# Attention reordered within its groups: six tiles ahead of the first transposes, logits at key blocks 0, 2, 3, 4, normalisations at 1, 3, 5, 6

## The chip, the cores and the metric

The kernel runs on the 8 cores of one Trainium2 chip. Each core has a matrix engine (TensorE, "PE" in the profile; "PEld" is its weight load), a vector engine (VectorE, "DVE"), a scalar engine (ScalarE, "ACT"), GpSimd ("POOL") and a queue engine (SyncE, "SP") that issues most of its DMAs. The metric is the device time of one execution in microseconds (us), that of the slowest of the eight cores.

## The reference

Two transformer blocks over 1024 tokens of width 1024, in float32. The part that the change touches is the sparse attention of the first block, and the gates and branches computed beside it:

```python
def dsa_attention(q, qi, wi, c, ki):            # per block of 128 queries
    s = jnp.einsum('bqhd,bkd->bqhk', qib, ki)
    score = jnp.einsum('bqhk,bqh->bqk', jax.nn.relu(s), wb)
    score = jnp.where(causal, score, -jnp.inf)
    _, sel = lax.top_k(score, k_top)            # 256 keys of each query
    logits = jnp.einsum('bqhd,bqkd->bqhk', qb, c_sel) * ATTN_SCALE
    p = jax.nn.softmax(jnp.where(valid, logits, -jnp.inf), axis=-1)
    return jnp.einsum('bqhk,bqkd->bqhd', p, c_sel)
...
g = jax.nn.sigmoid(g_raw + b_gate).reshape(B, L, N_BRANCH, D_MODEL)
m = g[:, :, 0] * y_a + g[:, :, 1] * y_b + g[:, :, 2] * y_c   # pool, attention, convolution
h = h + m @ w_o
```

A gated MLP follows, and a second block with spatial gating, a sliding window and a memory.

## The kernel before

**Work of a core.** A core computes 256 query tokens in two blocks of 128 (b = 0, 1) against 912 and 1040 keys. Nothing is sent between cores. Each product is done as three matmuls of a high and a low part (`three`, L595): high x high, low x high, high x low.

**Weights.** They come as 179 panels of up to 128 x 1024 values (512 KB), in a fixed order. SP loads panel after panel into one of four raw places (L527), ACT casts the high part (L1018, `high`; `prepare` and `ahead` say how far ahead of use), and POOL (L2051), or for some panels DVE (L1408), subtracts to get the low part. High and low parts lie in a ring of four places, and two more during the search. A raw place is loaded again when its last panel's low part is done; a ring place is cast into again when the tile that used it is done.

**Tiles.** A tile is one projection: 24 matmuls of 256 columns into one of eight PSUM banks, read out by ACT or DVE. PE waits with a tile until the bank's last one has been read.

**Search.** The 256th largest score of each row is found bit by bit in 31 steps (L1651 on). DVE counts for the first block (L1657), ACT for the second (L1210); PE does twelve convolution tiles and twelve gate and branch tiles meanwhile. The scores are multiplied by a sign in place first (L1647, `turn_by`) and multiplied back afterwards (L1699). Then `choose` turns the threshold into a mask in eight steps, for the first block ahead of the attention, for the second one step per key block of group 0. Its last step needs the table "unseen", which SP loads ahead of panel ("g2", 6), after PE's last search tile ("wa", 3) (L543).

**Attention.** Four groups g: block g // 2, four heads each. `logits(n)` (head n % 4 of group n // 4) multiplies queries and keys; `mask` (DVE, L1743) adds the mask and takes the maximum; `exp` (ACT, L1225) exponentiates; `probabilities` (DVE, L1758, L1760) normalises. For each key block r of 128 keys, `turn` transposes the four heads' probabilities into bank 0 or 1 (L786, waits for the group's four normalisations), ACT copies the high part (`pt_hi`, L1233), DVE the low part (`pt_lo`, L1765), and `weigh` multiplies with the keys into bank 2. A turn is issued two blocks ahead of its weigh. Groups 0 and 1 have eight key blocks, groups 2 and 3 nine. The logits of group g + 1 stand in blocks 0 to 3 of group g, its normalisations in blocks 2 to 5. `tail` is the logits of the last 16 keys, for the second block alone: 24 matmuls of 16 columns, kept in `tail_s`.

**Fillers.** Sixteen tiles, gates ("g2", 4 to 7) and ("g1", 0 to 7) and convolution products ("wc", 0 to 3), are placed among this by hand: three ahead of logits 2 and 3, two behind them, one in each of the key blocks named in `FILL_AT`, the last one behind group 3. All use bank 7. ACT reads the gates (L1188); DVE adds in the convolution tiles (L1609, L1611). Each engine's list follows the same tables, in its own code.

## Time and profile before

| | |
|---|---|
| time, median of 2 runs | 664.56 us (664.25 to 664.87) |
| profiled execution: its own time | 666.1 us |
| profiled execution: span of the slowest core | 664.0 us (cores: 655.7 to 664.0) |
| busy share of the span | PE 92%, DVE 69%, POOL 63%, ACT 58% |
| largest items of the chain that ended last | PE at L595 53%, POOL's low parts at L2051 5%, PE's transposes at L786 2% |

All times in the rows are microseconds from the first instruction of core 5, the slowest of the profiled execution. The granted clock is a share of TensorE's full speed. Matmuls are pipelined, so their starts overlap; a piece of work is read from the start of its first to the start of what follows.

### The profile page before, as it was taken

The page shows a single profiled execution, that of the slowest core. Times are in us where ns is not written, and L with a number is a line of the kernel's source. Part 1 is how long each engine was busy: PE and PEld are TensorE (multiplying, and loading weights), DVE is VectorE, ACT ScalarE, POOL GpSimd, SP SyncE. Part 2 cuts the span into 40 slices and gives each one's busy share as a digit, 9 for nine tenths or more (in the row PEclk, how much of TensorE's full clock was granted, in tenths as well). Part 3 has the DMA queues.
Part 4 walks back from the last instruction along what each step waited for, and adds up shares of the span by engine and source line. Part 5 has one row for each costly group of instructions (what it writes and reads, how often), then busy time and mean ns, then how long its engine had stood idle before and what let it go on. Part 6 is the DMA issues. An engine that isn't in the chain of part 4 may idle for free.

```text
span 664.0 us, 12156 instructions; the slowest of 8 cores (655.7 to 664.0 us)
## 1 busy us (share of the span) xinstructions
PE 612.0 (92%) x4632; PEld 576.6 (87%) x4632; DVE 457.0 (69%) x830; ACT 388.0 (58%) x644; POOL 419.7 (63%) x521
## 2 busy tenths in 40 slices
PE   2989999998999799998999999999999999987895
PEld 1989889898998799876899999999999999976783
DVE  2872999999989689867268766665765344346864
ACT  3873867567896545545465664544544645366762
POOL 1345999987995797410595665654655555764684
PEclk9999999998998899989999999999999999999979
DMA  8723333444554342203255468657864566546630
GB/s 242 253 76 117 96 127 128 155 138 153 159 159 188 96 159 96 65 0 127 65 160 170 148 192 303 190 164 223 302 187 147 164 197 204 167 162 218 213 104 33
DMA packets 29009, 103.69 MB, mean 156 GB/s; under 512 B 3332, under 2 KB 3976, under 8 KB 28824
## 3 DMA queue, kind: packets, MB, share of 16 engines
q1 hardware_dynamic: 28056, 99.72, 46.8%
q10 hardware_dynamic: 896, 3.21, 1.6%
q8 instruction: 37, 0.61, 0.4%
q14 instruction: 20, 0.16, 0.1%
HBM read 102.38 MB, written 0.53 MB: 155 GB/s over the span
## 4 chain that ended last, share of the span: by engine, by line
PE 56%; DVE 8%; POOL 6%; ACT 5%; issue 3%; DMA 1%; POOLq 0%; DVEq 0%; SPq 0%; ACTq 0%
PE ps L595 53%; POOL ring_lo L2051 4%; PE ps L786 2%; POOL more_lo L2051 1%; ACT ring_hi L1018 1%; DMA raw<-in_panels 1%; DVE pt_lo L1765 1%; DVE logit L1760 1%; DVE logit L1743 1%; ACT p L1358 0%; ACT more_hi L1018 0%; POOL early_lo L2051 0%; DVE vn_s L1975 0%; POOL x_tok L2061 0%; DVE acc_f L1885 0%
## 5 line engine op out<-in xcount | busy, mean ns | idle before, releaser
L2051 POOL TENSOR_TENSOR ring_lo<-raw,ring_hi 128x256 fp32r<-128x256 f32 (+1 forms) x376 | 313.5, 869 | 159.4 <-ACT ring_hi L1018 159.4
L1018 ACT CAST ring_hi<-raw 128x1024 fp32r<-128x1024 f32 (+1 forms) x127 | 131.2, 1039 | 36.5 <-PE ps L595 31.5
L595 PE MATMUL ps<-xo_hi,ring_hi 128*128 128x256 f32 (+1 forms) x344 | 101.7, 296 | 8.9 <-POOL ring_lo L2051 8.1
L595 PE MATMUL ps<-hn_hi,ring_hi 128*128 128x256 f32 x352 | 100.1, 284 | 0.0
L595 PE MATMUL ps<-hn_hi,ring_lo 128*128 128x256 f32 x352 | 99.6, 283 | 0.0
L595 PE MATMUL ps<-hn_lo,ring_hi 128*128 128x256 f32 x352 | 99.6, 283 | 0.0
L595 PE MATMUL ps<-xo_hi,ring_lo 128*128 128x256 f32 (+1 forms) x344 | 99.4, 289 | 0.0
L595 PE MATMUL ps<-xo_lo,ring_hi 128*128 128x256 f32 (+1 forms) x344 | 99.4, 289 | 0.0
L2051 POOL TENSOR_TENSOR ring_lo<-raw_more,ring_hi 128x256 fp32r<-128x256 f32 (+1 forms) x72 | 57.4, 829 | 42.4 <-ACT ring_hi L1018 42.4
L595 PEld LDWEIGHTS ps<-xo_hi,ring_hi 128*128 128x128 f32 x344 | 67.4, 196 | 13.5 <-POOL ring_lo L2051 9.7
L595 PEld LDWEIGHTS ps<-hn_hi,ring_hi 128*128 128x128 f32 x352 | 67.6, 192 | 0.8 <-issue 0.8
L595 PEld LDWEIGHTS ps<-hn_lo,ring_hi 128*128 128x128 f32 x352 | 67.6, 192 | 0.2 <-issue 0.2
L595 PEld LDWEIGHTS ps<-hn_hi,ring_lo 128*128 128x128 f32 x352 | 67.6, 192 | 0.0
L595 PEld LDWEIGHTS ps<-xo_lo,ring_hi 128*128 128x128 f32 x344 | 67.3, 196 | 0.2
L595 PEld LDWEIGHTS ps<-xo_hi,ring_lo 128*128 128x128 f32 x344 | 67.5, 196 | 0.0
L595 PE MATMUL ps<-a_hi,ring_hi 128*128 128x256 f32 x176 | 49.8, 283 | 0.0
L595 PE MATMUL ps<-a_lo,ring_hi 128*128 128x256 f32 x176 | 49.8, 283 | 0.0
L595 PE MATMUL ps<-a_hi,ring_lo 128*128 128x256 f32 x176 | 49.8, 283 | 0.0
L1408 DVE TENSOR_TENSOR ring_lo<-raw,ring_hi 128x1024 fp32r<-128x1024 f32 (+1 forms) x33 | 43.0, 1302 | 6.7 <-ACT ring_hi L1018 6.5
L1210 ACT ACTIVATE tested<-score,cand 128x1040 f32<-128x1040 f32 x31 | 36.1, 1165 | 16.9 <-DVE cand L1670 16.4
L1018 ACT CAST ring_hi<-raw_more 128x1024 fp32r<-128x1024 f32 (+1 forms) x33 | 33.3, 1021 | 19.2 <-PE ps L595 14.4
L1657 DVE TENSOR_SCALAR_CACHE_REDUCE tested<-score,cand,rank 128x912 f32<-128x912 f32 x31 | 37.9, 1222 | 1.2 <-DVE br_lo L1576 0.2
(431 smaller groups left out, 1689.5 us busy)
## 6 DMA issues: line engine op xcount, KB each, us to landing
raw<-in_panels SPq DMA_DIRECT2D x137, 512.0 KB, 3.9
raw_more<-in_panels SPq DMA_DIRECT2D x33, 512.0 KB, 4.8
x_rows<-in_x_rot ACTq DMA_DIRECT2D x4, 512.0 KB, 13.0
x_rows<-in_x_rot SPq DMA_DIRECT2D x4, 512.0 KB, 13.5
rows<-in_rows SPq DMA_DIRECT2D x1, 1538.0 KB, 9.1
raw_more<-in_panels SPq DMA_DIRECT2D x4, 384.0 KB, 3.8
raw<-in_panels SPq DMA_DIRECT2D x4, 384.0 KB, 4.1
mem_rows<-in_mem SPq DMA_DIRECT2D x2, 512.0 KB, 4.1
```

What stands on the lines that cost most here:

```text
L595: mm = pe.matmul(out_, a[x], b[y], start=first and i == 0, stop=last and i == 2)
L786: mm = pe.transpose(ps[0:k, n % 2, P * h:P * h + P], logit[:, g % 2, h, P * r:P * r + k], ident[:, :])
L1018: act.copy(w_parts(p)[0], raw_of(p)).then_inc(whi_done, 1)
L1210: act.activation(part(tested, 1), part(score, 1), ACT.Sign, bias=of(cand, 1), accum_out=of(count, 1)).then_inc(lead_done, 1)
L1408: dve.tensor_tensor(lo, raw_of(p), hi, ALU.subtract).then_inc(wlo_dve, 1)
L1657: dve.tensor_scalar(part(tested, 0), part(score, 0), of(cand, 0), of(rank, 0), ALU.is_lt, ALU.add, accum_out=of(count, 0)).then_inc(count_ ...
L1743: o = dve.tensor_tensor_reduce(logit[:, g % 2, h, 0:main], flat(logits_bank(n), main), score[:, SC_AT[b]:SC_AT[b] + main], 1.0, SENT, ALU. ...
L1760: dve.tensor_scalar(logit[:, g % 2, h, 0:nk], logit[:, g % 2, h, 0:nk], inv_sum[:, g % 2, h:h + 1], None, ALU.mult).then_inc(prob_done, 1)
L1765: dve.tensor_tensor(pt_lo[0:k, n % 3, :], ps[0:k, n % 2, :], pt_hi[0:k, n % 3, :], ALU.subtract).then_inc(ptlo_done, 1)
L2051: o = pool.tensor_tensor(lo[:, wide * j:wide * j + wide], src[:, wide * j:wide * j + wide], hi[:, wide * j:wide * j + wide], ALU.subtract)
```

## The change

Six edits, of which the first carries the rest:

1. Five filler tiles stand ahead of logits 2 and 3 and one behind them, six ahead of the first turn instead of five. The tables then give nine key blocks a filler instead of ten, and the logits and normalisations of the next group stand at other blocks.
2. The fillers' banks alternate: three of the six early ones go to banks 0 and 2, so that a tile need not wait until the one before it has been read. `TAIL_BANK` is 1.
3. The tail's matmuls are cut into four pieces of six, one behind each of the early fillers 1 to 4; ACT's copy of them comes after the second exponential.
4. The table "unseen" is loaded ahead of panel ("wc", 0) instead of ("g2", 6), so two panels go ahead of it.
5. ACT casts up to two panels more inside the last three steps of the search.
6. The signed scores have a place of their own, `signed_s`, so that they need not be turned back: two DVE instructions less.

```diff
-FILL_BANK = 7
-FILL_FIRST, FILL_NEXT = 3, 5
-FILL_AT = [(0, r) for r in range(7)] + [(1, 0), (2, 0), (3, 3)]
+FILL_BANK, OTHER_BANKS = 7, {1: 0, 3: 0, 5: 2}
+FILL_FIRST, FILL_NEXT = 5, 6
+FILL_AT = [(0, 0), (0, 2), (0, 4), (0, 6), (0, 7), (1, 0), (1, 6), (2, 0), (2, 7)]
+LOGITS_AT = {0: 0, 2: 1, 3: 2, 4: 3}
+PROB_AT = {1: (0,), 3: (1,), 5: (2,), 6: (3,)}
...
-STEP_BANK, TAIL_BANK = 2, 0
+STEP_BANK, TAIL_BANK = 2, 1
...
+        signed_s = place("signed_s", [P, sum(KEYS)], F32, XROWS + 24 * D)
...
-                    if PANELS[p] == ("g2", 6):
+                    if PANELS[p] == ("wc", 0):
                         sp.wait_ge(lin_full, TILE_AT["wa", 3] + 1)
                         sp.dma_start(unseen[:, :], I["unseen"]).then_inc(mask_load, 16)
...
                         n = FILLERS.index(key)
-                        if n == 0:
-                            has_left(LAST_IN[FILL_BANK])
-                        before = FILLERS[n - 1] if n else None
+                        same = [k for k in FILLERS[:n] if bank_of(k) == bank_of(key)]
+                        before = same[-1] if same else LAST_IN[bank_of(key)]
+                        if bank_of(key) == STEP_BANK:
+                            pe.wait_ge(cand_done, TOP_BIT + 2)
...
-                for key in FILLERS[:FILL_FIRST]:
+                for n, key in enumerate(FILLERS[:FILL_FIRST]):
                     filler(key)
+                    if n == 1:
+                        has_left(LAST_IN[TAIL_BANK])
+                    if n:
+                        tail(2 * n - 2)
+                        tail(2 * n - 1)
...
-                        if g < 3 and r < 4:
-                            logits(4 * (g + 1) + r)
+                        if g < 3 and r in LOGITS_AT:
+                            logits(4 * (g + 1) + LOGITS_AT[r])
                         weigh(g, r)
...
-                    prepare(min(PANEL_AT["cb", 0] + 1 + PACE * i // 10, PANEL_AT["wa", 3] + 2))
+                    prepare(min(PANEL_AT["cb", 0] + 1 + PACE * i // 10, PANEL_AT["wa", 3] + 2 + min(2, max(0, i + 3 - TOP_BIT))))
...
-                act.wait_ge(tail_full, 1)
-                act.copy(tail_s[:, :, :], ps[:, TAIL_BANK, 0:HEADS * META].rearrange("p (h k) -> p h k", h=HEADS)).then_inc(tail_read, 1)
-
                 for key in FILLERS[:FILL_FIRST]:
-                    fill(key, HOME - 2)
+                    fill(key)
...
-                    dve.tensor_scalar(part(score, b), part(score, b), of(turn_by, b), None, ALU.mult).then_inc(signed, 1)
+                    dve.tensor_scalar(part(signed_s, b), part(score, b), of(turn_by, b), None, ALU.mult).then_inc(signed, 1)
...
-                        dve.tensor_scalar(x, x, of(turn_by, b), None, ALU.mult).then_inc(done, 1)
...
-                        if g < 3 and r < 4:
-                            mask(4 * (g + 1) + r)
-                        if g < 3 and 2 <= r < 6:
-                            probabilities(4 * (g + 1) + r - 2)
+                        if g < 3 and r in LOGITS_AT:
+                            mask(4 * (g + 1) + LOGITS_AT[r])
+                        if g < 3:
+                            for h in PROB_AT.get(r, ()):
+                                probabilities(4 * (g + 1) + h)
```

ACT at the end of the search, before: the third last count (`tested`), the gate of tile ("g2", 3), the two last counts, the tail's copy, then the cast (`ring_hi`) of panel ("g2", 6).

```order
L1210 ACTIVATE tested,count<-score,cand 128x1040
L1188 ACTIVATE gate<-ps,half_bias 128x256
L1210 ACTIVATE tested,count<-score,cand 128x1040 x2
L1216 COPY tail_s<-ps 128x128
L1018 CAST ring_hi<-raw 128x1024
```

And in the change, from the same count on:

```order
L1225 ACTIVATE tested,count<-signed_s,cand 128x1040
L1033 CAST ring_hi<-raw 128x1024
L1203 ACTIVATE gate<-ps,half_bias 128x256
L1225 ACTIVATE tested,count<-signed_s,cand 128x1040
L1033 CAST ring_hi<-raw 128x1024
L1225 ACTIVATE tested,count<-signed_s,cand 128x1040
L1203 ACTIVATE gate<-ps,half_bias 128x256
```

The casts of ("g2", 6) and ("g2", 7) have moved ahead of the two last counts, the first of them ahead of the gate of ("g2", 3) too; the tail's copy has gone from here.

PE at key block 1 of group 0, before: the transposes (`logit` through `ident`), logits (`c`, `q`), the product with the keys (`pt`, `ck`) and the first matmul of the next block's tile (`cy`).

```order
L786 MATMUL ps<-ident,logit 128x128 x4
L595 MATMUL ps<-c_hi,q_hi 128x512
L595 MATMUL ps<-c_lo,q_hi 128x512
L595 MATMUL ps<-c_hi,q_lo 128x512
L595 MATMUL ps<-c_hi,q_hi 128x400
L595 MATMUL ps<-c_lo,q_hi 128x400
L595 MATMUL ps<-c_hi,q_lo 128x400
L595 MATMUL ps<-pt_hi,ck_hi 128x512
L595 MATMUL ps<-pt_lo,ck_hi 128x512
L595 MATMUL ps<-pt_hi,ck_lo 128x512
L595 MATMUL ps<-cy_hi,ring_hi 128x256
```

The same block in the change, where it has neither a tile ahead of it nor logits:

```order
L794 MATMUL ps<-ident,logit 128x128 x4
L602 MATMUL ps<-pt_hi,ck_hi 128x512
L602 MATMUL ps<-pt_lo,ck_hi 128x512
L602 MATMUL ps<-pt_hi,ck_lo 128x512
L602 MATMUL ps<-cy_hi,ring_hi 128x256
```

The block's six logits matmuls have moved to block 2, and its tile has moved ahead of the group.

DVE at the same key block of group 0, before: the low part of a transpose (`pt_lo`), a mask (`logit` with its maximum), step 1 of the second block's choice (`theta`, `score`), and the first instruction for the next tile.

```order
L1765 TENSOR_TENSOR pt_lo<-ps,pt_hi 128x512
L1743 ISA logit,row_max<-ps,score 128x912
L1743 ISA row_max 128x1
L1752 TENSOR_SCALAR neg_max<-row_max 128x1
L1698 TENSOR_TENSOR theta<-cand,sign 128x1
L1699 TENSOR_SCALAR score<-score,turn_by 128x1040
L1609 SCALAR_TENSOR_TENSOR gated<-gate,ps 128x512
```

And in the change:

```order
L1779 TENSOR_TENSOR pt_lo<-ps,pt_hi 128x512
L1772 RECIPROCAL inv_sum<-row_sum 128x1
L1774 TENSOR_SCALAR logit<-logit,inv_sum 128x912
L1713 TENSOR_TENSOR theta<-cand,sign 128x1
L1624 SCALAR_TENSOR_TENSOR gated<-gate,ps 128x512
```

The mask has moved to block 2, a normalisation of the next group has come to block 1, and the turning back of the scores is gone.

## Rows read from the trace of the kernel before

**Rows 1.** Windows: length, busy us (instructions) per engine, PE's granted clock, DMA.

```profile
core 5: us, PE busy (x) PEld busy (x) DVE busy (x) ACT busy (x) POOL busy (x), PEclk, DMA share, GB/s
202.00:324.00 122.00, 113.37 (x721) 99.94 (x720) 96.12 (x192) 64.59 (x107) 60.75 (x68) 0.96 0.30 104
...
232.00:266.50 34.50, 34.50 (x251) 32.12 (x249) 31.32 (x51) 17.18 (x27) 29.41 (x34) 1.00 0.36 123
...
285.00:290.00 5.00, 4.52 (x21) 3.87 (x20) 3.57 (x7) 2.60 (x4) 0.00 (x0) 0.67 0.00 0
```

**Rows 2.** Waits of PE from 202 to 324 us: total, times, longest.

```profile
PE ps L595 <- POOL ring_lo L2051: 2.6, 1, 2.6
PE ps L786 <- DVE pt_lo L1765: 2.2, 3, 1.0
PE ps L595 <- DVE pt_lo L1765: 2.1, 4, 1.0
PE ps L595 <- ACT gate L1188: 1.7, 2, 1.0
```

**Rows 3.** Chain of waits: start, length, engine, what, line, instructions.

```profile
202.61 7.68 DMA raw<-in_panels
...
236.59 4.80 PE ps L595 x33
241.38 0.44 PE ps L786 x4
...
271.35 2.09 PE ps L595 x9
...
320.53 0.70 PE ps L595 x3
...
367.40 8.65 PE ps L595 x72
```

**Rows 4.** PE's timeline: start, length, line, operation, in brackets idle time before it.

```profile
204.54 0.17 PE L595 MATMUL ps<-c_hi,q_hi 128*128 128x16 f32 x1
...
207.13 0.37 PE L595 MATMUL ps<-xo_hi,ring_hi 128*128 128x256 f32 x1
...
232.01 1.03 PE L786 MATMUL ps<-ident,logit 128*128 128x128 f32 x8
...
270.70 0.66 PE L786 MATMUL ps<-ident,logit 128*128 128x128 f32 x4 [0.29 <-DVE pt_lo L1765]
...
286.61 1.94 PE L786 MATMUL ps<-ident,logit 128*128 128x128 f32 x8
...
309.29 1.09 PE L786 MATMUL ps<-ident,logit 128*128 128x128 f32 x8
...
323.95 0.38 PE L595 MATMUL ps<-xo_hi,ring_hi 128*128 128x256 f32 x1
```

**Rows 5.** ACT's timeline at the end of the search.

```profile
198.11 1.04 ACT L1018 CAST ring_hi<-raw 128x1024 fp32r<-128x1024 f32 x1
...
204.30 0.46 ACT L1188 ACTIVATE gate<-ps,half_bias 128x256 f32<-128x256 f32 x1
...
206.95 1.17 ACT L1210 ACTIVATE tested<-score,cand 128x1040 f32<-128x1040 f32 x1 [0.65 <-DVE cand L1670]
```

**Rows 6.** DVE's timeline: turning back, masks, normalisation, the end of the second choice.

```profile
209.42 0.69 DVE L1699 TENSOR_SCALAR score<-score,turn_by 128x912 f32<-128x912 f32 x1
...
225.13 1.10 DVE L1743 CUSTOM_DVE_ANT_0 logit<-ps,score 128x912 f32<-128x912 f32 x1
...
230.19 0.84 DVE L1760 TENSOR_SCALAR logit<-logit,inv_sum 128x912 f32<-128x912 f32 x1
...
246.25 1.30 DVE L1699 TENSOR_SCALAR score<-score,turn_by 128x1040 f32<-128x1040 f32 x1
...
267.00 1.65 DVE L1724 SCALAR_TENSOR_TENSOR score<-score,unseen 128x1040 f32<-128x1040 f32 x1
```

**Rows 7.** POOL's timeline: low parts of six panels in the search, three after it.

```profile
187.54 16.81 POOL L2051 TENSOR_TENSOR ring_lo<-raw,ring_hi 128x256 fp32r<-128x256 f32 x24
211.45 13.00 POOL L2051 TENSOR_TENSOR ring_lo<-raw,ring_hi 128x256 fp32r<-128x256 f32 x12 [7.09 <-ACT ring_hi L1018]
```

More of the change, by code:

```diff
@@ L304, in build @@
         unseen = place("unseen", [P, sum(KEYS)], F32, XH + 8 * D)
+        signed_s = place("signed_s", [P, sum(KEYS)], F32, XROWS + 24 * D)
+        assert 24 * D + 4 * sum(KEYS) <= 33 * D
         tested_2 = place("tested_2", [P, KEYS[1]], F32, KI)
@@ L481, in bank_of @@
         def bank_of(key):
-            return FILL_BANK if key in FILLERS else BANK_OF[key]
+            if key in FILLERS:
+                return OTHER_BANKS.get(FILLERS.index(key), FILL_BANK)
+            return BANK_OF[key]
         def x_group(g):
@@ L800, in _, with tail @@
                 logits(1)
-                has_left(LAST_IN[TAIL_BANK])
-                for h in range(HEADS):
+                def tail(h):
                     mm = three(ps[:, TAIL_BANK, META * h:META * h + META], [a[:, h, P:OWN] for a in (q_hi, q_lo)], [a[:, T - META:T] for a in (c_hi, c_lo)], True, True)
-                mm.then_inc(tail_full, 1)
+                    if h == HEADS - 1:
+                        mm.then_inc(tail_full, 1)
                 def filler(key):
@@ L1209, in _ @@
                     act.wait_ge(signed, 2)
-                    act.activation(part(tested, 1), part(score, 1), ACT.Sign, bias=of(cand, 1), accum_out=of(count, 1)).then_inc(lead_done, 1)
-                    prepare(min(PANEL_AT["cb", 0] + 1 + PACE * i // 10, PANEL_AT["wa", 3] + 2))
+                    act.activation(part(tested, 1), part(signed_s, 1), ACT.Sign, bias=of(cand, 1), accum_out=of(count, 1)).then_inc(lead_done, 1)
+                    prepare(min(PANEL_AT["cb", 0] + 1 + PACE * i // 10, PANEL_AT["wa", 3] + 2 + min(2, max(0, i + 3 - TOP_BIT))))
                     for key in beside(2 * i) + beside(2 * i + 1):
                         dense(key)
-                act.wait_ge(tail_full, 1)
-                act.copy(tail_s[:, :, :], ps[:, TAIL_BANK, 0:HEADS * META].rearrange("p (h k) -> p h k", h=HEADS)).then_inc(tail_read, 1)
                 for key in FILLERS[:FILL_FIRST]:
-                    fill(key, HOME - 2)
+                    fill(key)
                 def exp(n):
@@ L1236, in _ @@
                     exp(h)
+                    if h == 1:
+                        act.wait_ge(tail_full, 1)
+                        act.copy(tail_s[:, :, :], ps[:, TAIL_BANK, 0:HEADS * META].rearrange("p (h k) -> p h k", h=HEADS)).then_inc(tail_read, 1)
                     if h == 2:
-                        fill(FILLERS[FILL_FIRST], HOME - 2)
+                        fill(FILLERS[FILL_FIRST])
                 for key in FILLERS[FILL_FIRST + 1:FILL_NEXT]:
@@ L1248, in _ @@
                             prob_high(g, r + 2)
-                        if g < 3 and 1 <= r < 5:
-                            exp(4 * (g + 1) + r - 1)
+                        if g < 3 and r - 1 in LOGITS_AT:
+                            exp(4 * (g + 1) + LOGITS_AT[r - 1])
                     act.wait_ge(pv_step, CH0[g + 1])
@@ L1656, in _ @@
                     dve.wait_ge(cand_done, i + 1)
-                    dve.tensor_scalar(part(tested, 0), part(score, 0), of(cand, 0), of(rank, 0), ALU.is_lt, ALU.add, accum_out=of(count, 0)).then_inc(count_done, 1)
+                    dve.tensor_scalar(part(tested, 0), part(signed_s, 0), of(cand, 0), of(rank, 0), ALU.is_lt, ALU.add, accum_out=of(count, 0)).then_inc(count_done, 1)
                     after = 1 << (bit - 1) if bit else 0
@@ L1688, in choose @@
                         dve.wait_ge(done, 2)
-                        dve.tensor_scalar(tested, x, of(below_cand, 1), of(rank, 1), ALU.is_le, ALU.add, accum_out=of(count, 1)).then_inc(done, 1)
+                        dve.tensor_scalar(tested, part(signed_s, 1), of(below_cand, 1), of(rank, 1), ALU.is_le, ALU.add, accum_out=of(count, 1)).then_inc(done, 1)
                         dve.wait_ge(done, 3)
@@ L1698, in choose @@
                         dve.tensor_tensor(t, of(cand, b), of(sign, b), ALU.mult).then_inc(done, 1)
-                        dve.tensor_scalar(x, x, of(turn_by, b), None, ALU.mult).then_inc(done, 1)
                     if step == 2:
-                        dve.wait_ge(done, at + 2)
+                        dve.wait_ge(done, at + 1)
                         dve.tensor_scalar(tested, x, t, 0.0, ALU.is_gt, ALU.add, accum_out=of(seen, b)).then_inc(done, 1)
@@ L1765, in prob_low @@
                     dve.tensor_tensor(pt_lo[0:k, n % 3, :], ps[0:k, n % 2, :], pt_hi[0:k, n % 3, :], ALU.subtract).then_inc(ptlo_done, 1)
-                for h in range(4):
+                mask(0)
+                mask(1)
+                probabilities(0)
+                for h in (2, 3):
                     mask(h)
-                    if h:
-                        probabilities(h - 1)
+                    probabilities(h - 1)
                 probabilities(3)
```

15 lines of the change are left out of this document (9 added, 6 removed).

## The prediction

> **What bounds the kernel now.** The windows view comes first, to see where the matrix engine (PE) loses time. From 202 to 324 us, from the first logits to the last gate tile, PE is busy 113.4 of 122 us, so 8.6 us are idle, and its granted clock averages 0.96, which is another 0.04 x 122 = 4.9 us of work at half speed [rows 1]. Everything that the diff moves is in this stretch. The waits view then names the idle time: 2.6 us for a weight panel's low part, 1.7 us for two gates read out of PSUM bank 7, 4.3 us for the low part of transposed probabilities [rows 2]. The chain of waits says why the panel is late: the load of panel ("g2", 6) is issued at 202.61, right behind the "unseen" load, and takes 7.68 us [rows 3]. PE's timeline gives the marks that I count from: 24 short tail matmuls fill 204.54 to 207.13, groups 0, 2 and 3 start their transposes at 232.01, 286.61 and 309.29, the third transpose of group 1 is at 270.70, the last gate tile starts at 323.95 [rows 4]. After 324 us nothing is reordered, and PE takes up the panels in the same order, so a gain there should reach the end.
>
> **The costs.** One tile is 8.65/3 = 2.88 us, a transpose step 0.44, a product with the keys ("weigh") 0.70. Logits plus weigh take 2.09 over 1024 keys, and logits plus weigh plus tile 4.80 over 912, so logits over 912 are 4.80 - 0.70 - 2.88 = 1.22 [rows 3].
>
> **The end of the search.** Two panel casts move into the last search iterations on ScalarE (ACT): ("g2", 6) ahead of the gate at 204.30, ("g2", 7) ahead of the last count at 206.95. A cast is 1.04; the last count waits 0.65 for VectorE (DVE) today, which hides part of one [rows 5]. The search ends some 0.7 to 0.9 later. DVE no longer turns the scores back, 0.69 at 209.42 [rows 6], so masking starts as before, within 0.2. If the casts found no slack, 2 x 1.04 - 0.69 = 1.4 would be lost; I keep that for the range. The gate at 204.30 frees bank 7, so the first filler tile waits for it: 204.30 + 1.04 + 0.46 = 205.8 instead of 204.54, a new idle time of 1.3 on PE.
>
> **Up to the first transposes.** PE now does logits(0), logits(1), five tiles with the tails between them, logits(2) and (3), one tile more. The panels of the first two late tiles are loaded before the "unseen" load and cast in the search, so the 7.68 us no longer stand ahead of a tile. Their low parts, like those of the next tiles, come from GpSimd (POOL) at 13.00/3 = 4.33 us a panel in this stretch, and today POOL had stood idle 7.09 us before it [rows 7]. The low part of ("wc", 0) I place at about 216.3, PE wants it at 219.3; with that cover of 3 us gone, PE would wait what is missing. Tiles alternate between banks 7 and 0, so the 1.7 us for gates go. Then logits(2) ends at 204.54 + 1.3 + 5 x 2.88 + 2.59 (tails) + 1.22 = 224.1. From there DVE and ACT have the same work as today: mask of head 2 to the end of the last normalisation, 225.13 to 230.19 + 0.84, that is 5.9 us [rows 6]. The first transposes start at 224.1 + 0.1 + 5.9 = 230.1. PE is ready at 224.1 + 1.22 + 2.88 = 228.2 and idles 1.9. Against 232.01 that is 1.9 earlier, with one tile more done.
>
> **Group 0 is DVE's.** From the first transposes (232.01) to the end of the second block's mask (267.00 + 1.65 = 268.65) it is 36.6 us [rows 4, 6], in which DVE adds in four tiles of the convolution branch, takes eight low parts, masks and normalises four heads and chooses the second block's keys. The changed order has the same instructions in it, less one turn of the scores, 1.30 at 246.25. PE has two tiles fewer in the group, so DVE is the late engine, and its idle time in the stretch (34.50 - 31.32 = 3.18) [rows 1] should go, all of it at best. So the mask ends at 230.1 + 36.6 - 1.3 - 3.2 = 262.2 at best, 265.4 if no idle time goes; I take 262.2, because the waits in it are for PE or for copies that follow PE. From there to the third transpose of group 1 it is 270.70 - 268.65 = 2.05 as now [rows 4]: 264.2. PE waits there nearly 2 us, with tile ("g1", 3) behind it where now it is ("g1", 4).
>
> The 1.30 itself has two prices. On 912 columns the same operation took 0.69 with POOL idle; on 1040 columns 1.30 with POOL busy [rows 6]. The Trainium skill ("SBUF — State Buffer", Who interferes with whom) says that VectorE's two-port operations and GpSimd take turns on a shared port pair, each blocking the other for a whole instruction. By that rule half a microsecond of the 1.30 is waiting that the next two-input operation of DVE would inherit, and the gain would be 0.69 x 1040/912 = 0.8, an estimate, 0.5 less than by the row. No run here shows the operation gone yet.
>
> **Groups 1 to 3 are PE's.** Normalisations leave key blocks 4 and 5, where DVE had three in a row, and come one at a time at blocks 1, 3, 5, 6; logits skip block 1. With two blocks between a transpose and its use, the low parts (0.7 each) should no longer be late. Group 1 from 264.2: four blocks with logits at 2.09 + 0.44 = 2.53, two without at 1.14, one tile, two weighs: 10.1 + 2.3 + 2.9 + 1.4 = 16.7, so group 2 starts at 280.9 (now 286.61), with the same tiles done. Group 2: two transposes 0.9, two tiles 5.8, four blocks of 2.53, three of 1.14, two weighs: 21.6, so group 3 starts at 302.5 (now 309.29), with one tile more done. Group 3 keeps today's course, 323.95 - 309.29 = 14.66, less its tile: 11.8. The last gate tile starts at 314.3 instead of 323.95: 9.65 us earlier. Half-clock stretches of today are in the times compared, so their going is in the sum.
>
> Against that stand the new idle times (1.3, 1.9, about 2). Today the clock fell to its lower level (1.2 GHz) between 285 and 290, right after PE had waited for low parts: mean 0.67 over 5 us, a loss of 0.33 x 5 = 1.65 [rows 1, 2]. I charge half of one such fall, 0.8. The gain is 8.85.
>
> **The sum.** The profiled execution has a span of 664.0 and a time of 666.1; the median of the runs is 664.56, 1.5 below it. So 655.15 of span, and 664.56 - 8.85 = 655.7 as the time to be measured. Over 2%, about what a measurement of this kernel can tell from no change, would be 13.3 us, down to 651.3.
>
> **Rivals.**
> 1. *Most of the loss goes.* The ceiling is 8.6 + 4.9 = 13.5 us, if every idle time and every half-clock stretch goes: 651.0. For it: the late load and the bank are removed by construction. Against it: three new waits are in the sum above. 650.5 to 652, chance 0.07, of which 0.05 is over 2%.
> 2. *Group 0 stays as long as it is and the gaps cost clock.* If DVE's idle 3.2 us are not for PE, and the gaps at 228 and 262 each bring a fall of 1.65 (0.8 charged): 8.85 - 3.2 - 2.5 = 3.15 gained, 661.4. For it: DVE is busy 31.3 of 34.5 us there today, POOL slows its operations, and moving tiles off a group that DVE sets only moves PE's idle time. 658.5 to 662.5, chance 0.18.
> 3. *The search waits for the casts: slower.* ACT runs in order. If panel ("g2", 7) has not landed when its cast comes up, at about 206.8, the last count stands behind the cast, and the search, the masks and the first transposes move one for one. Its load is issued when the low part of ("wa", 3) is done, the fourth of the six panels that POOL converts from 187.54 on, 187.54 + 4 x 2.80 = 198.7 [rows 7], so there are 8 us; today a load that shared the queue with the "unseen" load took 7.68, and here that load comes behind. It costs from a landing after 206.8 on, and decides at 8.85 us beyond that, a load of 17 us: then 665 to 668. Chance 0.04, half of it over 2%.
> 4. *The gain is given back.* If the tiles after 324 us wait for weights, their conversion on POOL (16.81/6 = 2.80 a panel at its quickest) [rows 7] being as long as PE's work on them, PE arrives earlier and waits: 662.5 to 665. Against it: the loads follow the order of use and come earlier with it. Chance 0.05.
>
> **How the numbers follow.** My forecast holds 0.66, from 652 to 658.5: its upper end is the sum with 1.4 for the casts and one more fall of 1.65. Rivals 2, 1 and 4 have 0.18, 0.07 and 0.05, rival 3 has 0.04. The range from 651.5 to 660.5 takes in the forecast, part of rival 1 and most of rival 2. Faster by over 2%: 0.05; within 2%: 0.93; slower: 0.02.
>
> **What would show it.** Right: no wait of PE for a panel's low part between 202 and 230; a wait of about 1.3 before the first filler; first transposes near 230 with ("wc", 1) done; the second block's mask ending near 262; groups 2 and 3 starting near 281 and 302; waits for pt_lo in group 1 and 2 gone; clock at its upper level (2.4 GHz) through group 1. Wrong: a cast of ("g2", 7) that begins late; DVE idle inside group 0, or group 0 still ending after 266; granted clock near 0.67 after the gaps; PE waiting for ring_lo after 315.

## The result, and the profile after

The change takes 659.63 us (median of 11 runs, 657.55 to 661.36); its ratio to the kernel before, measured beside it (median of 10 runs 666.23), is 0.9897, 95% interval 0.9875 to 0.9919. Of 664.56 that is a gain of 6.85 us (5.4 to 8.3); forecast were 8.85, and a time of 655.7. The profiled execution, with 657.55 the quickest of the runs, has a span of 655.4 (cores 650.2 to 655.4; before 655.7 to 664.0). In some executions of any of these kernels one die shows a mean granted clock of 0.83 to 0.97 and takes longer, so the mean spans below leave out dies whose median clock is under 0.975, and a ratio that rests mostly on such runs is not used.

Cores begin their first logits at different times, from 196.8 to 202.1 before (198.6 in the mean) and from 197.2 to 199.2 after (198.4). So all marks from here on are counted from the first logits of their own core, by PE's timeline: 202.05 on core 5 before, 198.89 on core 5 after.

PE's waits in the attention stage after the change, first on core 5, then on core 7, the slowest; total, times, longest:

```profile
PE ps L794 <- DVE pt_lo L1779: 2.4, 2, 1.4
PE ps L794 <- DVE logit L1774: 2.0, 1, 2.0
PE ps L602 <- ACT gate L1203: 1.2, 1, 1.2
...
PE ps L794 <- DVE logit L1774: 2.6, 2, 2.2
PE ps L794 <- DVE pt_lo L1779: 2.4, 2, 1.4
PE ps L602 <- ACT gate L1203: 1.2, 1, 1.2
PE ps L602 <- issue: 0.2, 1, 0.2
```

The wait for a panel's low part and the 1.7 for gates are gone, 4.3 for pt_lo have become 2.4 [rows 2], and two new waits stand there: 1.2 for the gate that frees bank 7, 2.0 or 2.2 ahead of the first transposes. PE's timeline on core 5 has them at their places:

```profile
202.75 0.36 PE L602 MATMUL ps<-xo_hi,ring_hi 128*128 128x256 f32 x1 [1.21 <-ACT gate L1203]
...
227.22 1.09 PE L794 MATMUL ps<-ident,logit 128*128 128x128 f32 x8 [1.97 <-DVE logit L1774]
...
261.36 0.66 PE L794 MATMUL ps<-ident,logit 128*128 128x128 f32 x4 [1.42 <-DVE pt_lo L1779]
...
278.31 1.10 PE L794 MATMUL ps<-ident,logit 128*128 128x128 f32 x8
...
300.08 1.10 PE L794 MATMUL ps<-ident,logit 128*128 128x128 f32 x8
...
311.92 0.38 PE L602 MATMUL ps<-xo_hi,ring_hi 128*128 128x256 f32 x1
```

These are the marks of [rows 4]. Counted from the first logits, with the forecast's times less 202.05:

| core 5 | before | forecast | after |
|---|---|---|---|
| first transposes of group 0 | 29.96 | 28.05 | 28.33 |
| second block's mask ends (DVE) | 66.60 | 60.15 | 60.42 |
| third transpose of group 1 | 68.65 | 62.15 | 62.47 |
| group 2 starts | 84.56 | 78.85 | 79.42 |
| group 3 starts | 107.24 | 100.45 | 101.19 |
| last gate tile starts | 121.90 | 112.25 | 113.03 |
| from there to the core's end | 340.05 | as before | 340.08 |

On core 5 the stage is 8.87 us shorter. Over the eight cores it is 7.2 (121.3 to 114.1). On core 5 PE does the same 721 matmuls in 107.46 us of busy time instead of 113.37, with a granted clock of 1.00 instead of 0.96 [rows 1], and idles 3.1 less. In the mean over the cores the busy time is 4.0 less and the idle time 3.2. By the granted clock of each core's stage (0.96 to 0.99 before; 1.00 on five cores and 0.99 on three after), 3.2 of these 4.0 are stretches at half clock that no longer come. The windows view shows the difference between cores: length, busy time of PE, PEld, DVE, ACT and POOL, then PE's granted clock. First core 5: stage, first transposes to mask end, the 5 us behind the first transposes; then the same three on core 7.

```profile
198.89:311.92 113.03, 107.46 (x721) 95.00 (x719) 94.30 (x190) 64.64 (x107) 60.30 (x68) 1.00 0.34 103
227.22:259.31 32.09, 32.09 (x229) 29.55 (x230) 31.49 (x51) 15.20 (x24) 20.21 (x21) 1.00 0.28 87
227.20:232.20 5.00, 4.98 (x40) 4.85 (x41) 4.90 (x8) 2.56 (x4) 3.44 (x5) 1.00 0.42 131
...
198.68:314.30 115.62, 109.11 (x720) 96.55 (x718) 95.28 (x190) 64.94 (x107) 58.58 (x68) 0.99 0.33 102
227.62:261.70 34.08, 33.67 (x229) 31.09 (x230) 32.29 (x51) 15.19 (x24) 19.05 (x21) 0.95 0.28 84
227.60:232.60 5.00, 4.98 (x30) 4.98 (x31) 4.24 (x6) 2.12 (x3) 2.60 (x4) 0.68 0.47 145
```

Core 7 loses 2.0 us of group 0 (34.08 for 32.09): its clock fell to the lower level (1.2 GHz) right behind the 2.23 us in which PE had waited. Cores 1 and 3 show the same. DVE then waits once for PE's slow tile. DVE's waits in group 0, first core 5 before, then core 7 after:

```profile
DVE gated L1609 <- PE ps L595: 2.5, 2, 1.4
DVE pt_lo L1765 <- ACT pt_hi L1233: 0.9, 2, 0.7
...
DVE gated L1624 <- PE ps L602: 1.2, 1, 1.2
```

On core 5 DVE goes through group 0 without a wait after the change.

The end of the search, ACT on core 5 (against [rows 5]):

```profile
201.21 1.03 ACT L1033 CAST ring_hi<-raw 128x1024 fp32r<-128x1024 f32 x1
202.14 0.47 ACT L1203 ACTIVATE gate<-ps,half_bias 128x256 f32<-128x256 f32 x1
...
203.66 1.03 ACT L1033 CAST ring_hi<-raw 128x1024 fp32r<-128x1024 f32 x1
204.60 1.16 ACT L1225 ACTIVATE tested<-signed_s,cand 128x1040 f32<-128x1040 f32 x1
```

The gate stands behind a cast, and PE's first filler behind the gate; the last instruction of the search starts 7.35 after the first logits, where it was 6.61.

### The profile page after: what moved, and what is told of

It is laid out like the page before. It is cut to its first block, busy times and chain, and to the rows that moved or that the text cites. A ratio compares the mean times of both kernels' runs of the same rounds, so it can differ in the third digit from the quotient of the medians.

```text
span 655.4 us, 12155 instructions; the slowest of 8 cores (650.2 to 655.4 us)
## 1 busy us (share of the span) xinstructions
PE 607.9 (93%) x4632; PEld 572.5 (87%) x4632; DVE 451.5 (69%) x828; ACT 388.5 (59%) x644; POOL 419.5 (64%) x521
## 4 chain that ended last, share of the span: by engine, by line
PE 48%; DVE 9%; POOL 5%; ACT 5%; issue 3%; DMA 2%; POOLq 0%; SPq 0%; DVEq 0%; ACTq 0%
PE ps L602 45%; POOL ring_lo L2068 3%; PE ps L794 2%; DMA raw_more<-in_panels 1%; ACT ring_hi L1033 1%; POOL more_lo L2068 1%; DVE logit L1757 1%; DVE pt_lo L1779 1%; DVE logit L1774 1%; ACT p L1373 0%; ACT tested L1225 0%; ACT more_hi L1033 0%; DVE vn_s L1992 0%; POOL x_tok L2078 0%; DVE prior L1728 0%
## 5 line engine op out<-in xcount | busy, mean ns | idle before, releaser
L602 PE MATMUL ps<-xo_hi,ring_hi 128*128 128x256 f32 (+1 forms) x344 | 99.6, 289 | 3.7 <-POOL ring_lo L2068 2.4
L602 PE MATMUL ps<-xo_lo,ring_hi 128*128 128x256 f32 (+1 forms) x344 | 97.3, 283 | 0.0
L602 PE MATMUL ps<-xo_hi,ring_lo 128*128 128x256 f32 (+1 forms) x344 | 97.2, 283 | 0.0
L602 PEld LDWEIGHTS ps<-xo_hi,ring_hi 128*128 128x128 f32 x344 | 65.2, 190 | 8.3 <-issue 4.5
L602 PEld LDWEIGHTS ps<-xo_lo,ring_hi 128*128 128x128 f32 x344 | 65.2, 190 | 0.2
L602 PEld LDWEIGHTS ps<-xo_hi,ring_lo 128*128 128x128 f32 x344 | 65.2, 190 | 0.0
L1033 ACT CAST ring_hi<-raw_more 128x1024 fp32r<-128x1024 f32 (+1 forms) x33 | 33.4, 1023 | 20.1 <-PE ps L602 14.3
L1225 ACT ACTIVATE tested<-signed_s,cand 128x1040 f32<-128x1040 f32 x31 | 36.1, 1164 | 11.8 <-DVE cand L1685 11.2
L1549 DVE SCALAR_TENSOR_TENSOR score<-relu_s,w_tok,score 128x456 f32<-128x456 f32 (+2 forms) x40 | 35.0, 874 | 5.7 <-ACT relu_s L1154 2.2
```

The source lines that it names most:

```text
L602: mm = pe.matmul(out_, a[x], b[y], start=first and i == 0, stop=last and i == 2)
L1033: act.copy(w_parts(p)[0], raw_of(p)).then_inc(whi_done, 1)
L1225: act.activation(part(tested, 1), part(signed_s, 1), ACT.Sign, bias=of(cand, 1), accum_out=of(count, 1)).then_inc(lead_done, 1)
L1549: dve.scalar_tensor_tensor(out=score[:, a:a + w], in0=relu_s[:, r, 0:w], scalar=w_tok[:, blk, h:h + 1], in1=score[:, a:a + w], op0=ALU.mul ...
```

## The experiments

All kernels in one table: marks from the first logits, means over the eight cores of one profiled execution; the mean span of cores with its standard error over dies; the ratio to the kernel before.

| | first transposes | mask ends | last gate tile | mean span | ratio (95%) |
|---|---|---|---|---|---|
| before | 29.2 | 65.8 | 121.3 | 660.6 ± 0.1 | |
| the change | 28.5 | 61.5 | 114.1 | 654.0 ± 0.2 | 0.990 (0.988 to 0.992) |
| e5, the change again | 28.5 | 61.9 | 114.7 | 654.4 ± 0.2 | 0.989 (0.984 to 0.994) |
| e12, before + edits 4, 5 | 29.2 | 65.8 | 120.7 | 659.9 ± 0.4 | 0.998 (0.995 to 1.002) |
| e2, without 4 and 5 | 35.7 | 68.6 | 121.4 | 661.3 ± 0.3 | 1.000 (0.996 to 1.005) |
| e9, without 5 | 34.5 | 67.2 | 119.8 | 659.4 ± 0.2 | 0.995 (0.992 to 0.997) |
| e10, without 4 | 36.1 | 69.1 | 121.7 | 660.9 ± 0.2 | 0.997 (0.995 to 0.999) |
| e4, one bank | 35.2 | 67.8 | 120.4 | 660.2 ± 0.2 | 0.998 (0.994 to 1.003) |
| e11, bank 2 only | 29.7 | 63.3 | 116.1 | 655.4 ± 0.4 | 0.987 (0.983 to 0.992) |
| e3, old tables | 28.2 | 60.2 | 113.9 | 653.5 ± 0.2 | 0.994 (0.989 to 1.000), not used |
| e8, other fill places | 28.3 | 61.6 | 119.9 | 660.1 ± 0.2 | 0.999 (0.994 to 1.003) |
| e1, turned back | 28.3 | 62.3 | 114.9 | 654.9 ± 0.4 | 0.988 (0.982 to 0.995) |
| e6, four ahead | 26.8 | 60.0 | 112.8 | 653.1 ± 0.3 | none |
| e7, three edits more | 27.6 | 59.3 | 112.7 | 652.6 ± 0.3 | 0.985 (0.979 to 0.990) |

**The load and the casts (edits 4 and 5).** First both undone in the change (e2):

```diff
-                    if PANELS[p] == ("wc", 0):
+                    if PANELS[p] == ("g2", 6):
...
-                    prepare(min(PANEL_AT["cb", 0] + 1 + PACE * i // 10, PANEL_AT["wa", 3] + 2 + min(2, max(0, i + 3 - TOP_BIT))))
+                    prepare(min(PANEL_AT["cb", 0] + 1 + PACE * i // 10, PANEL_AT["wa", 3] + 2))
```

> The change with edits 4 and 5 undone together: the table unseen is loaded ahead of panel (g2, 6) again, and ACT makes no extra cast inside the search. My theory, the late panel would cost its old wait and more, because its successors queue behind it on POOL at 4.33 us each: PE starts the first filler 1.2 earlier, then waits for a low part, some 4 us ahead of the third filler and about 1 ahead of the next two; the first transposes come at 31.5 to 33 after the first logits instead of 28.5, and the last gate tile 3 to 4.5 later than 114.1. The search ends at 6.6 after the first logits instead of 7.3. Rival: DVE sets the first transposes, and the late panel goes into its slack: transposes at 28 to 28.5, last gate tile at 114.

Measured: the whole gain is gone. The wait for the late panel is not 2.6 us as before but up to 7.3 (core 3, waits of PE):

```profile
PE ps L602 <- POOL ring_lo L2068: 7.3, 1, 7.3
```

The direction was as expected, the size (first transposes 7.2 later) twice what I had worked out. The low part comes at about the same time as before, 16.5 after the first logits on this core and 16.1 on core 5 of the kernel before; but PE asks for it 4.2 earlier (9.3 for 13.4): most of the tail (2.0), a fall of the clock behind it (1.7) and a longer wait for a gate (0.5) stood ahead of that tile before. And with six tiles ahead of the first transposes, more work stands behind that panel than in the old order.

Edit 5 alone undone (e9), the second half of the diff above:

> The change with edit 5 alone undone: no extra cast inside the search, the table unseen still behind panels (g2, 6) and (g2, 7). If the casts matter by themselves: the search ends at 6.6 after the first logits (7.3 with them) and the first filler waits 0.2 instead of 1.15, but the high part of (g2, 6) is done only near 7.1 and POOL's low parts follow at 4.3 each, so PE waits for ring_lo some 2 us ahead of the third filler and 0.8 ahead of the next two; first transposes near 31 after the first logits instead of 28.5, last gate tile near 116.5. If the load alone was what the late-load run lost by: no wait for ring_lo, last gate tile at 113.5 to 114.5.

Measured on core 2: two waits for ring_lo, 4.6 together, in place of the 1.15 for bank 7, and the clock at its lower level behind the longer one (waits of PE; window of 218 to 223 us).

```profile
PE ps L602 <- POOL ring_lo L2068: 4.6, 2, 3.4
...
218.00:223.00 5.00, 5.00 (x32) 5.00 (x32) 1.73 (x6) 0.60 (x2) 5.00 (x8) 0.66 0.59 196
```

The direction was as expected, the size again larger: first transposes at 34.5 instead of 31, last gate tile at 119.8 instead of 116.5. The casts matter by themselves: they give POOL, which needs longer for a panel here (13.00/3 = 4.33 [rows 7]) than PE for a tile (2.88), its head start. They cost the search 0.7 us and are worth 5 to 6 in the end.

Edit 4 alone undone (e10), the first half of the diff; the casts stay in the search:

> The change with edit 4 alone undone: the table unseen is loaded ahead of panel (g2, 6) again, while the casts of (g2, 6) and (g2, 7) stay inside the search. This makes rival 3 of the prediction real: the last counts stand on ACT behind a cast whose panel has not landed. If the mechanism is as told there: the search ends 3 to 6 us later than 7.3 after the first logits, the first transposes near 32 to 35, the last gate tile at 118 to 121. If ACT's casts don't hold the search, its end stays within 1 us of 7.3 and the late panel shows only as PE's wait for ring_lo.

Measured: the search ends at 13.0 instead of 7.3, last gate tile at 121.7, slightly past the expected range. ACT on core 2, the cast of ("g2", 6), which waits 4.66 us for its panel (7.30 on core 0), with the last two counts behind it:

```profile
204.75 1.04 ACT L1033 CAST ring_hi<-raw 128x1024 fp32r<-128x1024 f32 x1 [4.66 <-DMA raw<-in_panels]
206.07 1.15 ACT L1225 ACTIVATE tested<-signed_s,cand 128x1040 f32<-128x1040 f32 x1
```

So rival 3 of the prediction is a real mechanism of this kernel, and edit 4 is what keeps it away.

Both edits in the kernel before (e12), the diff of e2 the other way round:

> The kernel before with edits 4 and 5 of the change alone: the table unseen behind panels (g2, 6) and (g2, 7), and their casts inside the search. The wait for ring_lo (1.1 to 3.4 on six of eight cores before) goes; the search ends 0.66 later and the first filler waits 1.1. If this wait was what the old order lost: first transposes 0.5 to 1 earlier than 29.2 after the first logits (mean), last gate tile at 120.3 to 121 instead of 121.3, time 0 to 1 lower. If the load was the main part of the whole gain, last gate tile at 117 or earlier.

Measured: last gate tile at 120.7, as the first case has it, though the first transposes are no earlier (29.2), and a mean span 0.9 ± 0.5 lower than that of the kernel before in the same runs (660.8). PE's waits on core 3:

```profile
PE ps L595 <- DVE row_max L1743: 3.9, 1, 3.9
...
PE ps L595 <- ACT gate L1188: 2.0, 3, 0.7
```

The late panel is gone, and PE waits for DVE's mask instead: the old order has only three tiles ahead of logits 2.

**The banks (edit 2).** All fillers in bank 7 (e4), then only the sixth in another one (e11: `{5: 2}`):

```diff
-FILL_BANK, OTHER_BANKS = 7, {1: 0, 3: 0, 5: 2}
+FILL_BANK, OTHER_BANKS = 7, {}
...
-                        has_left(FILLERS[3])
+                        has_left(LAST_IN[0])
...
-                    if n == 0:
-                        has_left(FILLERS[5])
```

> The change with all fillers in bank 7 (edit 2 undone, the tail's bank kept). My theory: a gate must be read before the next tile, and what the tail's six short matmuls (0.57) don't hide of it shows as waits of PE for a gate, 0.1 to 0.9 for each of four tiles; logits 2 come 0.5 to 2 later, the first transposes with them, and the last gate tile at 114.6 to 116. Rival: the tail pieces hide the gates altogether, and nothing moves.

> The change with only the sixth filler (wc, 1) in another bank (2); the five ahead of logits 2 and 3 all use bank 7. In the one-bank run PE waited 5.5 us ahead of (wc, 1) for DVE's read of (wc, 0), which stands behind four normalisations in DVE's list, and 0.66 once for a gate. If the first is what the banks are for: that wait is gone here, the 0.66 stays, first transposes near 29 after the first logits (35.2 in the one-bank run, 28.5 in the change), last gate tile 114.3 to 115.3. If bank 0 for the second and fourth filler matters as much, the last gate tile is at 117 or later.

Measured: 6.3 us lost with one bank, by a wait that neither of my two theories had (core 0, waits of PE):

```profile
PE ps L602 <- DVE gated L1622: 5.5, 1, 5.5
...
PE ps L602 <- ACT gate L1201: 1.8, 2, 1.1
```

The sixth tile, ("wc", 1), waits until DVE has read the fifth, ("wc", 0), out of bank 7. DVE does that behind the four normalisations, so the tile that should fill PE's time before the first transposes can only start when they could. Bank 2 for this one tile removes the wait (e11); the other two banks save the 0.66 for a gate. e11's first transposes are 1.2 later than the change's; its last gate tile, 116.1 in the mean, lies between the two cases expected. It is 114.4 on the one core whose clock stayed up, 115.6 to 117.3 on the others.

**The tail (edit 3)** has no run of its own, and neither has the sixth tile ahead of the first transposes. The traces show one thing that cutting the tail removes. In the old order its 24 matmuls of 16 columns stand in one block, and the clock fell right behind that block on nine of 16 cores (the kernel before and e12); with the pieces it fell there on none of 16 (the change and e5). Core 5, from 5 to 10 us after the first logits, before, then after:

```profile
207.05:212.05 5.00, 4.69 (x27) 4.42 (x26) 4.84 (x14) 2.63 (x5) 0.60 (x1) 0.66 1.00 405
...
203.89:208.89 5.00, 5.00 (x46) 5.00 (x44) 4.57 (x13) 3.57 (x6) 5.00 (x8) 1.00 0.82 256
```

In the kernel before, PE waits behind these tiles for a panel or a mask, which hides some or all of the loss; what edit 3 is worth in time stays open.

**The tables and the places of the fillers (edit 1).** Old tables in the change (e3), and new tables with two fillers moved (e8):

```diff
-LOGITS_AT = {0: 0, 2: 1, 3: 2, 4: 3}
-PROB_AT = {1: (0,), 3: (1,), 5: (2,), 6: (3,)}
+LOGITS_AT = {0: 0, 1: 1, 2: 2, 3: 3}
+PROB_AT = {2: (0,), 3: (1,), 4: (2,), 5: (3,)}
```

```diff
-FILL_AT = [(0, 0), (0, 2), (0, 4), (0, 6), (0, 7), (1, 0), (1, 6), (2, 0), (2, 7)]
+FILL_AT = [(0, 0), (0, 2), (0, 4), (0, 6), (0, 7), (1, 0), (1, 1), (2, 0), (2, 1)]
```

> The change with the old places of logits (key blocks 0 to 3) and normalisations (2 to 5), fillers and banks as in the change. My theory, these two tables only serve the low parts: group 0 stays set by DVE (mask end 61.5, give or take 0.7), and the waits for pt_lo in groups 1 and 2 come back, 0.97 + 0.49 and 0.97 + 0.17 + 0.49, with a fall of the clock (1.65) on some cores behind them: last gate tile 3.1 to 4.8 later than 114.1. Rival: the places matter to DVE in group 0, and the mask ends over 1 us later, with groups 1 and 2 as in the change.

> The change with the fillers of key blocks 6 of group 1 and 7 of group 2 moved to block 1 of the same groups. The run with the old tables showed that the low parts' waits at the end of group 1 do not come back with the old places of logits and normalisations. If it is the fillers at the groups' ends that cover them, the waits for pt_lo come back here with the new tables: 0.97 + 0.49 at the end of group 1 and as much at the end of group 2, last gate tile 2.5 to 3.3 later than 114.1. If the new places of normalisations cover them, groups 1 and 2 stay as they are (18.4 and 21.8 us from turn to turn) and the last gate tile at 114.

Measured: without the new tables nothing is lost (113.9 for 114.1; mean span 0.5 to 0.9 lower), and the second block's mask even ends 1.3 earlier (60.2 for 61.5). The waits for pt_lo on core 2 are 2.7 in all, against 2.4 in the change. With the two fillers moved, 5.8 are lost and the waits are back, although the tables are the new ones. Waits of PE on core 2, then a window over the end of group 1 and the start of group 2 on core 3:

```profile
PE ps L794 <- DVE logit L1774: 3.1, 2, 2.4
PE ps L602 <- DVE pt_lo L1779: 2.1, 3, 0.9
PE ps L794 <- DVE pt_lo L1779: 2.0, 2, 1.4
...
278.00:293.00 15.00, 13.68 (x86) 12.53 (x87) 7.13 (x15) 7.65 (x12) 5.64 (x8) 0.89 0.00 0
```

Seven of eight cores have that 0.89: a stretch at half clock (0.11 x 15 = 1.65 us) behind the waits. Six cores have a second one in group 3, from 106 us after the first logits on. So a tile near the end of a group, where there are no logits left, covers the low parts there. Both of my theories for e3 were wrong; of the two cases for e8 the first came, at twice its price (5.8 for 2.5 to 3.3), as it had waits in it and no falls of the clock.

**The turned scores (edit 6)**, in place and turned back again (e1; the counts then read `score`):

```diff
-                    dve.tensor_scalar(part(signed_s, b), part(score, b), of(turn_by, b), None, ALU.mult).then_inc(signed, 1)
+                    dve.tensor_scalar(part(score, b), part(score, b), of(turn_by, b), None, ALU.mult).then_inc(signed, 1)
...
+                        dve.tensor_scalar(x, x, of(turn_by, b), None, ALU.mult).then_inc(done, 1)
```

> The change with edit 6 alone undone: the scores are multiplied by the sign in place again and turned back by two DVE instructions, 912 columns ahead of group 0 and 1040 inside it. Marks are counted from the first logits of each core, as means over the cores; in the change the second block's mask ends at 61.5, the last gate tile starts at 114.1. First theory, the removed instruction was worth its row (1.30): the mask ends 1.3 later, near 62.8, and the last gate tile near 115.4. Second theory, half a microsecond of it was waiting that any DVE instruction there inherits: 0.8 later, near 62.3 and 114.9. Third, DVE's idle time in group 0 takes it up: 61.5 and 114.1. In all three the first transposes stay at 28.5, because DVE waits 2.0 us for logits 2 before them and the 0.69 of the first block goes into that wait.

Measured: the mask ends 0.4 to 0.8 later in the mean. On cores whose clock stayed up, first transposes to mask end takes 33.3 (four cores), and 32.1 to 32.7 in the change (seven cores of two executions): a price of 0.6 to 1.2. The three of the seven cores with POOL as long busy in that stretch as in e1 (20.2 and 20.1) give 1.2, the four others (19.6 to 19.7) 0.6. The third theory falls, since DVE has no wait there to take it up; between the other two the runs don't decide.

**DVE and PE ahead of the first transposes.** The change again (e5), logits 2 and 3 behind four tiles instead of five (e6), and that with two more edits (e7):

```diff
-FILL_FIRST, FILL_NEXT = 5, 6
+FILL_FIRST, FILL_NEXT = 4, 6
+TAIL_AT = {1: (0, 1), 2: (2, 3, 4), 3: (5, 6, 7)}
...
-                        tail(2 * n - 2)
-                        tail(2 * n - 1)
+                        for h in TAIL_AT[n]:
+                            tail(h)
```

And in e7, beside the old tables for group 0:

```diff
-                    prepare(min(PANEL_AT["cb", 0] + 1 + PACE * i // 10, PANEL_AT["wa", 3] + 2 + min(2, max(0, i + 3 - TOP_BIT))))
+                    prepare(min(PANEL_AT["cb", 0] + 1 + PACE * i // 10, PANEL_AT["wa", 3] + 2 + min(2, max(0, i + 2 - TOP_BIT))))
```

> The change itself, beside the next three on one chip. Marks as in its own profile: first transposes 28.5 after the first logits, second mask's end 61.5, last gate tile 114.1 (means over the cores), PE's wait of 2.0 to 2.4 ahead of the first transposes on every core, and on some cores a granted clock near 0.67 over the 5 us behind it. Ratio to the kernel before near 0.990.

> The change with logits 2 and 3 behind the fourth early filler instead of the fifth (two fillers then stand behind them), and the tail's pieces behind fillers 1 to 3. My theory: DVE, which waited 2.0 us for logits 2 while PE did the fifth filler, and PE, which then waited 2.0 to 2.4 for DVE, no longer wait for each other: first transposes near 26.7 after the first logits, wait ahead of them under 0.4, the granted clock at 1.0 behind it on all cores; since DVE sets group 0, all of it reaches the last gate tile: 111.2 to 112 instead of 114.1, and a time 2 to 3.5 below the change's. Rival: the fall of the clock comes from elsewhere and group 0 is not set by DVE's start: transposes earlier, last gate tile at 113.5 or later.

> As the run with four fillers ahead, with two more edits: the extra casts of the search start one step later (one cast of two then stands behind the last count, and none ahead of the gate that frees bank 7), and group 0 has the old places of logits and normalisations, groups 1 and 2 the new ones. Expected: first filler's wait 0.1 instead of 1.15; search end near 7.0 after the first logits instead of 7.3; second mask's end 0.6 earlier than by the four fillers alone; last gate tile at 110 to 111, a time 3 to 4.5 below the change's. If the casts are not worth a wait (the panels are late instead), a wait for ring_lo stands ahead of the third or fourth filler and the last gate tile stays at 111.5 or later.

Measured: e5 repeats the change. In e6 the wait ahead of the first transposes is gone, they come at 26.8, and none of the eight cores has the fall behind them. The 5 us behind the first transposes on core 3, first e5, then e6:

```profile
228.10:233.10 5.00, 4.97 (x30) 4.98 (x31) 4.25 (x6) 2.12 (x3) 3.10 (x5) 0.66 0.47 145
...
229.00:234.00 5.00, 4.68 (x38) 4.46 (x38) 4.93 (x7) 2.04 (x4) 5.00 (x7) 1.00 0.36 105
```

But the last gate tile comes at 112.8, not 111.2 to 112: group 0 takes 33.3 where it took 32.1 to 32.7. Two windows from the first transposes to the mask's end, the change on core 0, then e6 on core 0:

```profile
225.45:257.53 32.08, 32.08 (x229) 29.55 (x229) 31.49 (x51) 15.16 (x24) 20.21 (x21) 1.00 0.27 85
...
225.03:258.32 33.29, 32.44 (x230) 29.65 (x230) 32.69 (x51) 15.06 (x24) 23.13 (x25) 1.00 0.32 97
```

The same 51 instructions of DVE take 1.2 longer, with POOL busy 2.9 longer beside them. But POOL's busy time alone does not set it: on core 4 of the change DVE takes 32.07 beside 19.65 of POOL. Which instructions meet seems to count as well; no run isolates that. e6's mean span is 1.3 ± 0.4 below e5's, less than the 2 to 3.5 expected. e7 is the shortest kernel of all: its mean span is 1.8 ± 0.4 below e5's, and its timed runs are 656.41 to 659.82 against 658.08 to 661.72. Its gain in the profile (2.0) is less than the 3 to 4.5 expected, since PE now waits 1.3 for the mask that frees the bank of logits 2. The clock falls behind that wait on cores 2, 5 and 6, and on four others in group 3, from 102 us after the first logits on. Core 7 has no fall (its waits of PE):

```profile
PE ps L796 <- DVE pt_lo L1781: 2.0, 3, 1.0
PE ps L604 <- DVE row_max L1759: 1.3, 1, 1.3
```

## Why the prediction was right, and where it was not

The time, 659.63, lies inside the stated range of 651.5 to 660.5, but above the forecast's own 652 to 658.5 and in rival 2's 658.5 to 662.5. Of the 3.9 us above 655.7, some 1.7 are the starting point: 664.56 was the median of two runs, and ten runs beside the change have 666.23. The rest is gain that did not come.

**The end of the search: right.** "Some 0.7 to 0.9 later" was 0.74, the new wait of 1.3 was 1.21. Masking was to start as before, within 0.2; on core 5 it starts 0.39 later (17.49 after the first logits, before 17.10).

**Up to the first transposes: right in the sum, with one term off.** PE's idle time of 1.9 was 1.97 to 2.36. The low part of ("wc", 0) was to come 3 us ahead of its use. It came with no cover. Its panel is loaded behind "unseen" now, and on core 7 ACT's cast waited 1.76 for it; POOL began the low part at 209.00, the first quarter alone took 2.49 beside `choose`, and PE started the tile at 216.26, after a pause of 0.23.

**Group 0 is DVE's: right, with other shares.** The mask ended at 60.42 where 60.15 was forecast, and group 0 took 32.09 us where 32.1 was. All of DVE's waits on core 5 went, as forecast, but some idle time stayed. Core 5 before, over the same stretch as 227.22:259.31 after:

```profile
232.01:268.65 36.64, 36.64 (x269) 34.26 (x268) 33.44 (x52) 17.18 (x27) 31.55 (x35) 1.00 0.38 129
```

DVE's idle time fell from 3.20 to 0.60, 2.6 and not 3.2. Its busy time fell by 1.95 and not by 1.3, so that the sum of 4.5 came out all the same. The 1.30 was charged whole; e1 puts it between 0.6 and 1.2. The rule of the Trainium skill ("SBUF — State Buffer", Who interferes with whom) would have had the mask end 0.5 later, at 60.65, and core 5 lies in the middle. What a row shows is one small instruction of two SBUF inputs, `theta`, on core 5 before, with POOL idle [rows 7], and after, with POOL busy from 236.87 on:

```profile
209.35 0.15 DVE L1698 TENSOR_TENSOR theta<-cand,sign 128x1 f32<-128x1 f32 x1
...
238.03 0.70 DVE L1713 TENSOR_TENSOR theta<-cand,sign 128x1 f32<-128x1 f32 x1
```

The same section of the Trainium skill says that a DVE instruction with two SBUF inputs contends with a GpSimd instruction that reads SBUF, and the traces agree: half a microsecond of the 0.70 is not its own work. In all profiled executions here `theta` takes 0.15 where POOL is idle and 0.28 to 0.71 where it is busy.

**Groups 1 to 3: the times right, the reason wrong.** 16.7, 21.6 and 11.8 were forecast; 16.95, 21.77 and 11.84 came (differences of the timeline's marks). Of the waits for low parts, the one that was to be nearly 2 is 1.42, and the other 0.97 stands in group 3, as before. But the step "with two blocks between a transpose and its use, the low parts should no longer be late" credits the tables, and e3 shows that nothing is lost without them. It was the tiles at (1, 6) and (2, 7), which I had counted only as work moved, that cover the ends of the groups (e8).

**The clock: mis-sized, and not the whole shortfall.** The gain fell 2.0 us short (6.85 for 8.85). "I charge half of one such fall, 0.8" is one term that was too small. The time is that of the slowest core. In the six profiled executions with the gap of about 2 us ahead of the first transposes and no late panel (the change, e1, e3, e5, e8, e11), 28 of 48 cores show the half-speed stretch behind it, so one of eight has it almost surely. On core 7 it cost 2.0 of group 0, 1.2 more than charged. The other 0.7 by which core 7's last gate tile is later than core 2's (115.62 and 112.94) stands ahead of the gap (first transposes at 28.95 and 28.23). That is the clock half of rival 2, and it came; its other half, group 0 staying as long as it was, did not.

The path has its part as well. Core 5 has no fall, and its last gate tile still comes 0.78 later than the path without one had it (113.03 for 112.25). That its stage is 8.87 shorter where 8.85 was forecast is luck: the fall that was charged did not come there, and the path was longer by as much. Core 5 also stood 0.6 above the mean of the cores before (121.9 for 121.3). So in the mean over the cores it is 9.65 - 0.78 - 0.6 - 1.07 = 7.2. The 1.07 is how far the mean stands above core 5 after the change, for the most part by the falls on cores 1, 3 and 7. How the 2.0 of the measured time splits among these terms, no run shows.

**After 324 us: right.** The way from the last gate tile to the end is 340.05 and 340.08 on core 5, and 340.7 and 340.5 in the mean over the cores: rival 4 had nothing in it. Rival 1 fell with the three waits that the sum had. Rival 3 did not come, and e10 shows what it costs.

**What the sum could not see** is that its gains are not separate. I priced the late panel at what PE waited for it before (2.6) and the banks at the waits for gates (1.7). In the new order each of edits 2, 4 and 5 carries 5 to 8 us, because six tiles in a row need their panels and their banks; without any one of them most of the gain is lost, and two of them put into the old order bring 0.7 to 0.9. Nor does it price the clock by itself: by PE's account stretches at half clock that went are 3.2 of the 7.2 in the mean over the cores, and the sum had them only inside the times that it compared.

## What to carry to other kernels

A wait's price in the old order is no measure of what its removal is worth in a new one: ask what stands behind it there, and undo one support at a time. A tile placed to fill PE's time is worth nothing if its bank is read out by an engine that has the awaited work ahead of the read. In this kernel a gap of 2 us on PE costs its length and, on 28 of 48 cores, a fall of 1.65 us of clock on top; with eight cores and the slowest one counted, charge the whole.

## What was not expected of the hardware

Whether the clock falls is not fixed by the gap. The same gap of 1.97 us was followed by the lower level on some cores and not on others within one execution (e5: cores 0 and 5, not 2 and 7), and two executions of one kernel had 3 cores of 8 with a fall and then 6. Nor does it take a gap: the block of 24 short matmuls had a fall behind it on nine of 16 cores. And DVE's instructions stretch where POOL's work stands beside them, by amounts that matter at this size: a normalisation of 912 columns took 0.69 to 1.26, the masks, which read one operand from PSUM, 1.09 to 1.11, in the group 0 of five profiled kernels (before, the change, e1, e6, e7).
